# Reordering vector and scalar work at four stage entries of a two-block network kernel

**Trace summary.** One profiled execution on the slowest core, in us unless ns is written; L12 is line 12 of the kernel. 1 busy time (PEld: TensorE's weight loads), 2 busy tenths in 40 slices (PEclk: granted clock), 3 DMA queues, 4 the chain that ended last, 5 costly groups with the idle time before them and its releaser, 6 DMA issues.

```text
span 1746.5 us, 24655 instructions
## 1 busy us (share of the span) xinstructions
PE 1695.5 (97%) x8729; PEld 1380.8 (79%) x8729; DVE 1016.4 (58%) x1600; ACT 842.5 (48%) x1472; POOL 701.0 (40%) x795
## 2 busy tenths in 40 slices
PE   8999999989999999999989999999999999999998
PEld 6877777757786667878878888888888888888887
DVE  5578685687458855376658657877634443222222
ACT  5465665786366654356532345565423331313131
POOL 2634445426442014411123432324345455555554
PEclk9999999999999999999999999999999999999999
DMA  7362624223231002201048521112133223333333
GB/s 223 109 193 77 189 85 121 86 84 85 77 90 45 17 20 81 61 25 37 25 154 256 180 61 37 49 49 61 49 97 97 84 85 97 97 96 96 96 97 109
DMA packets 217151, 160.55 MB, mean 92 GB/s; under 512 B 8334, under 2 KB 190615, under 8 KB 217047
## 3 DMA queue, kind: packets, MB, share of 16 engines
q1 hardware_dynamic: 201758, 125.50, 25.0%
q10 hardware_dynamic: 15288, 33.66, 5.8%
HBM read 156.98 MB, written 2.16 MB: 91 GB/s over the span
## 4 chain that ended last, share of the span: by engine, by line
PE 65%; issue 12%; DVE 8%; ACT 7%; POOL 7%; DMA 1%; ACTq 0%; POOLq 0%; DVEq 0%; SPq 0%
PE ps L665 14%; PE ps L669 14%; PE ps L666 14%; POOL wl L615 7%; PE ps L3184 3%; PE ps L3182 3%; PE ps L3181 3%; PE ps L2238 2%; PE ps L2220 1%; PE ps L1685 1%; ACT wh L628 1%; PE ps L1653 1%; PE ps L2777 1%; PE ps L2227 1%; PE ps L2743 1%
## 5 line engine op out<-in xcount | busy, mean ns | idle before, releaser
L615 POOL TENSOR_TENSOR wl<-raw,wh 128x256 fp32r<-128x256 f32 (+1 forms) x775 | 677.6, 905 | 985.8 <-ACT wh L628 985.8
L665 PE MATMUL ps<-ah,wh 128*128 128x512 f32 (+1 forms) x1144 | 457.2, 400 | 8.3 <-DVE al L793 2.2
L669 PE MATMUL ps<-ah,wl 128*128 128x512 f32 (+1 forms) x1144 | 446.7, 390 | 0.2
L666 PE MATMUL ps<-al,wh 128*128 128x512 f32 (+1 forms) x1144 | 445.7, 390 | 0.0
L628 ACT ACTIVATE wh<-raw 128x1024 fp32r<-128x1024 f32 (+1 forms) x220 | 230.6, 1049 | 299.2 <-PE ps L669 153.3
L665 PEld LDWEIGHTS ps<-ah,wh 128*128 128x128 f32 (+1 forms) x1144 | 213.6, 187 | 62.5 <-issue 8.6
L669 PEld LDWEIGHTS ps<-ah,wl 128*128 128x128 f32 (+1 forms) x1144 | 213.4, 187 | 49.2 <-POOL wl L615 1.9
L666 PEld LDWEIGHTS ps<-al,wh 128*128 128x128 f32 (+1 forms) x1144 | 213.7, 187 | 43.8 <-issue 1.7
L665 PE MATMUL ps<-bh,wh 128*128 128x512 f32 (+1 forms) x332 | 134.1, 404 | 8.1 <-DVE merged L2639 2.8
L669 PE MATMUL ps<-bh,wl 128*128 128x512 f32 (+1 forms) x332 | 130.8, 394 | 0.8 <-POOL wl L615 0.7
L666 PE MATMUL ps<-bl,wh 128*128 128x512 f32 (+1 forms) x332 | 130.0, 392 | 0.0
(11 more groups left out here) (470 smaller groups left out, 2965.4 us busy)
## 6 DMA issues: line engine op xcount, KB each, us to landing
raw<-w_mlp SPq DMA_DIRECT2D x64, 512.0 KB, 3.9
raw<-w_in SPq DMA_DIRECT2D x52, 512.0 KB, 3.8
raw<-ssm_w_in SPq DMA_DIRECT2D x40, 512.0 KB, 3.9
ada_late<-w_ada ACTq DMA_DIRECT2D x16, 1024.0 KB, 7.0
ada_raw<-w_ada ACTq DMA_DIRECT2D x16, 512.0 KB, 4.7
cum_rows<-cum_saved ACTq DMA_DIRECT2D x16, 512.0 KB, 3.9
raw<-ssm_w_out SPq DMA_DIRECT2D x16, 512.0 KB, 3.4
raw<-mla_w_in SPq DMA_DIRECT2D x11, 512.0 KB, 4.0
```

Of the source, the lines that this page charges most:

```text
L615: nc.gpsimd.tensor_tensor(wl[:, s, part], raw[:, s, part], wh[:, s, part].bitcast(F32), ALU.subtract).then_inc(lo_ready, LOW_PIECES * (par ...
L665: nc.tensor.matmul(dst, w_hi[k], x_hi[k], start=k == 0, stop=False)
L666: nc.tensor.matmul(dst, w_hi[k], x_lo[k], start=False, stop=False)
L669: ins = nc.tensor.matmul(dst, w_lo[k], x_hi[k], start=False, stop=k == n - 1)
```

**Starting point.**

| what | before |
|---|---|
| time, median of 3 (lowest to highest) | 1749.3 us (1748.59 to 1751.31) |
| time of the profiled execution | 1748.29 us |
| its span | 1746.5 us |
| PE busy | 1695.5 us (97%) |
| DVE busy | 1016.4 us (58%) |
| ACT busy | 842.5 us (48%) |
| POOL busy | 701.0 us (40%) |
| granted TensorE clock, share of full speed | 0.998 |

**Reference program.**

```python
def first_block(...):
    h = x
    for l in range(DEPTH):                        # layer 0: mixer, layer 1: latent attention
        hn = rms_norm(h, g_pre[l])
        if l < N_A_LAYERS:
            h = h + mamba2_mixer(hn, ...)
        else:
            shared_kv = mla_shared_kv(h, ...)     # its own norm of the same h
            h = h + mla_mixer(hn, ...)            # softmax over earlier tokens, 16 heads
    return rms_norm(h, g_final)

def hybrid_layer(x, ctx, mod_x, mod_c, ...):
    sh1, sc1, gt1, sh2, sc2, gt2 = mod_x          # from silu(c) @ w_ada + b_ada
    hx = modulate(rms_norm_2(x, norm1), sh1, sc1)
    hc = modulate(rms_norm_2(ctx, norm1), mod_c[0], mod_c[1])
    ...                                           # q, k, v and gates from hx @ w_in and hc @ w_in
    attn_x = gqa_attention(qx, [kx, kc], [vx, vc])            # 8 heads, softmax over 768 keys
    gla_x = gla_output(...)
    x = x + gt1 * ((sigmoid(ga) * (attn_x @ w_br_attn) + sigmoid(gg) * (gla_x @ w_br_gla)) @ w_out)
    return x + gt2 * sq_relu_mlp(modulate(rms_norm_2(x, norm2), sh2, sc2), w_mlp1, w_mlp2)
```

**Change tried.** In the order of the program:

- In the mixer's last group, output sums and gates of the head pairs are taken in another order (`heads`), and in the group before it the second half of one output is added before the third convolution instead of behind it.
- In latent attention, the scores of a tile wait for the exponentials of the tiles whose bank they overwrite, not for all four of the head before.
- At the entry of latent attention, ACT makes the root of the mean square and the context's squares ahead of the 8 scaled inputs for keys and values (`gained_high`), and DVE makes their low parts behind the second unit's result.
- `sums_clear` of the last norm stands ahead of the last head pair's gate.
- In grouped attention, the first maximum stands ahead of the turn of the second query, and `low_q` ahead of the scaling of a score tile.
- `branch_a`'s first product has a bank of its own (3) and waits for the low part of each head as it comes to it; the high part of a weight for it is made before the last head's.
- In `branch_a` DVE does the late modulation behind the product of each step instead of ahead of it, in steps of 2, 2, 2, 2, 3, 3, 2, 0.

```diff
--- before.py
+++ after.py
@@ -90,6 +90,7 @@
 LATE_BLOCKS = 6 * DC // ADA_W - CTX_BLOCKS
 LATE_KS = DC // 2
 LATE_STEPS = (2,) * DC
+LATE_BEHIND = (2, 2, 2, 2, 3, 3, 2, 0)
 
 
 def _gla_fills():
@@ -1453,15 +1454,12 @@
                     c = c.rearrange("p (k n) -> p k n", k=2)
                     nc.vector.tensor_tensor(z, z, cb, ALU.mult)
                     nc.vector.tensor_tensor(c, c, late_c, ALU.mult).then_inc(sem("mix_ready"), 1)
-                    if g == GROUPS - 1 and h in (3, 5):
-                        output("ssm", GROUPS - 2, 10, 2, ((h - 3) // 2,))
+                    if g == GROUPS - 1 and h == 3:
+                        output("ssm", GROUPS - 2, 10, 2, (0,))
+                    if h % 2 and h >= 3:
+                        take((h - 3) // 2)
                     if g == GROUPS - 1 and h == 5:
-                        take_y(1)
-                    elif g == GROUPS - 1 and h == 7:
-                        take_gate(1)
-                        take(2)
-                    elif h % 2 and h >= 3:
-                        take((h - 3) // 2)
+                        output("ssm", GROUPS - 2, 10, 2, (1,))
                     if g < CTX_BLOCKS // 2:
                         modulate(GH * g + h)
                     elif g == CTX_BLOCKS // 2 and h < 7:
@@ -1529,8 +1527,11 @@
                 convolve("ssm", g, g + 1, 1)
                 if g < GROUPS - 2:
                     output("ssm", g, 10, 0, (0,))
+                if g == GROUPS - 2:
+                    output("ssm", g, 10, 0, (1,))
                 convolve("ssm", g, g + 1, 2)
-                output("ssm", g, 10, 0, (1,))
+                if g < GROUPS - 2:
+                    output("ssm", g, 10, 0, (1,))
                 convolve("ssm", g, g + 1, 3)
                 if g < CTX_BLOCKS // 2:
                     take_modulation(g)
@@ -1644,11 +1645,13 @@
                 pe.wait_ge(sem("k_taken"), h + 1)
                 pe.wait_ge(sem("q_taken"), h + 1)
                 pe.wait_ge(sem("q_roped"), h + 1)
-                if h:
-                    pe.wait_ge(sem("exp_done"), h * TT)
-                else:
+                if h == 0:
                     pe.wait_ge(sem("padded"), 2)
                 for t in range(TT):
+                    if h and t:
+                        pe.wait_ge(sem("exp_done"), (h - 1) * TT + t + 1)
+                    elif h:
+                        pe.wait_ge(sem("exp_done"), (h - 1) * TT + 2)
                     b, at_ = SCORE_AT[t]
                     nc.tensor.matmul(bank(b)[:, at_:at_ + SEEN[t]], query(h, slice(0, P))[:, t * P:(t + 1) * P],
                                      keys[h % 2][:, h // 2, 0:SEEN[t]], start=True, stop=False)
@@ -1744,12 +1747,12 @@
                 act.wait_ge(unit_done, unit("mla_in", 0, n) + 1 + CREDIT)
                 split_ahead(act, "mla_in", 0, n)
 
+            next_split(0)
+            norm_rstd_of(act, "mla", D, dst=x_rstd)
+            norm_squares(act, "ctx", chunk(ctx_f), CTX, count=DC)
+            next_split(1)
             for j in range(DC):
                 gained_high(act, bh, j, V_GKV)
-            next_split(0)
-            norm_rstd_of(act, "mla", D, dst=x_rstd)
-            next_split(1)
-            norm_squares(act, "ctx", chunk(ctx_f), CTX, count=DC)
             next_split(2)
             norm_rstd_of(act, "ctx", D, CTX)
             norm_high(act, "ctx", chunk(ch), lambda j: mod[:, j, 1:2], CTX, count=DC // 2)
@@ -1869,8 +1872,6 @@
 
         def dve_mla(dve):
             dve.sem_inc(norm_v_ready, 2 * DC)
-            for j in range(DC):
-                gained_low(dve, bh, bl, j, V_GKV, DC + j)
 
             def take_in(n):
 
@@ -1912,10 +1913,13 @@
                          chunk(ch, half * (DC // 2)), chunk(cl, half * (DC // 2)), lambda j: mod[:, half * (DC // 2) + j, 1:2], CTX,
                          at_=half * (DC // 2), count=DC // 2)
 
-            for n in range(4):
-                take_in(n)
-                if n == 1:
-                    sum_ctx()
+            take_in(0)
+            sum_ctx()
+            take_in(1)
+            for j in range(DC):
+                gained_low(dve, bh, bl, j, V_GKV, DC + j)
+            take_in(2)
+            take_in(3)
             norm_ctx(0)
             take_in(4)
             norm_ctx(1)
@@ -2019,10 +2023,10 @@
                     elif j < 3:
                         rope_q(u, 2 * j - 2)
                         rope_q(u, 2 * j - 1)
+            sums_clear(dve, "final", 2)
             gate(MH // 2 - 1)
             gate_low(MH // 2 - 1)
             head_tables(dve)
-            sums_clear(dve, "final", 2)
             with trips(dve, UNITS["mla_out"][2]) as i:
                 for n in range(2):
                     dve.wait_ge(unit_done, unit("mla_out", i, n) + 1 + CREDIT)
@@ -2393,6 +2397,7 @@
                     split_ahead(act, "gqa", 0, q_unit(j + 1))
                 if t == 3:
                     stack_high(j)
+            split_ahead(act, "branch_a", 0, 0)
             high(QH - 1)
             done(act, 4)
 
@@ -2495,8 +2500,8 @@
             turn_k(1)
             low_k(0)
             turned_k(1)
+            top(0)
             turn_q(1)
-            top(0)
             scale_k(1)
             scale(0)
             for n in range(NQ):
@@ -2505,6 +2510,8 @@
                     low(j - 1)
                 if n + 1 < NQ:
                     top(n + 1)
+                if t == 2 and j + 1 < QH:
+                    low_q(j + 1)
                 if n + 1 < NQ:
                     scale(n + 1)
                 if t == 0 and j + 1 < QH:
@@ -2513,8 +2520,6 @@
                     low_k(1)
                 if t == 1 and j + 1 < QH:
                     scale_q(j + 1)
-                if t == 2 and j + 1 < QH:
-                    low_q(j + 1)
                 if t == 3 and j + 2 < QH:
                     turn_q(j + 2)
                 if t == 3 and j < QH // 2:
@@ -2529,6 +2534,8 @@
 
         LATE_DONE = [sum(LATE_STEPS[:i]) // 2 for i in range(DC)]
 
+        ENTRY_BANK = 3
+
         def pe_branch(pe, name):
 
             def late_sums(block):
@@ -2551,6 +2558,10 @@
                         continue
                     x = ((ah, al), (bh, bl))[n]
                     unit_ready(pe, name, i, n)
+                    if name == "branch_a" and i == 0:
+                        head_low = lambda k: pe.wait_ge(acc_free[1], ACC0["gqa"][1] + 2 + k + 1)
+                        project(bank(ENTRY_BANK), name, n, chunk(bh), chunk(bl), DC, P, before=head_low).then_inc(unit_done, 1)
+                        continue
                     pe.wait_ge(acc_free[n], i + (ACC0[name][n] + 1))
                     if name == "branch_g" and i == 0 and n == 0:
                         project(bank(0), name, 0, chunk(ah), chunk(al), DC, P, ks=range(0, DC // 2))
@@ -2583,7 +2594,8 @@
                 act.wait_ge(unit_done, i * 2 + (unit(name, 0, 0) + 1 + CREDIT))
                 act.wait_ge(taken, i + AHEAD)
                 nc.scalar.activation(branch_gate[:], bank(0), ACT.Sigmoid).then_inc(acc_free[0], 1)
-                split_ahead(act, name, i, 0)
+                if name == "branch_g" or i:
+                    split_ahead(act, name, i, 0)
                 if name == "branch_a" and LATE_STEPS[i]:
                     load_late(act, late + 2)
                 act.wait_ge(unit_done, i * 2 + (unit(name, 0, 1) + 1 + CREDIT))
@@ -2629,20 +2641,19 @@
                 ins_.then_inc(sem("ada_used"), 1)
 
             for i in range(DC):
-                if first:
-                    for m in range(late, late + LATE_STEPS[i]):
-                        modulate_late(m)
-                    late += LATE_STEPS[i]
                 dve.wait_ge(unit_done, i * 2 + (unit(name, 0, 1) + 1 + CREDIT))
                 dve.wait_ge(acc_free[0], i + (ACC0[name][0] + 2))
                 if first:
-                    nc.vector.tensor_tensor(merged[:, i], bank(1), branch_gate[:], ALU.mult).then_inc(acc_free[1], 1)
+                    nc.vector.tensor_tensor(merged[:, i], bank(1 if i else ENTRY_BANK), branch_gate[:], ALU.mult).then_inc(acc_free[1], 1)
                 else:
                     dve.wait_ge(taken, i + AHEAD)
                     nc.vector.tensor_tensor(branch_prod[:], bank(1), branch_gate[:], ALU.mult).then_inc(acc_free[1], 1)
                 dve.wait_ge(acc_free[1], i + (ACC0[name][1] + 2))
                 if first:
                     dve.sem_inc(taken, 1)
+                    for m in range(late, late + LATE_BEHIND[i]):
+                        modulate_late(m)
+                    late += LATE_BEHIND[i]
                 else:
                     nc.vector.tensor_tensor(merged[:, i], merged[:, i], branch_prod[:], ALU.add).then_inc(taken, 1)
                     if i:
```

**Outcome.** The kernel now needs 0.66% less time.

| what | before | after |
|---|---|---|
| time, median (lowest to highest) | 1748.96 us (1748.59 to 1751.31, 4 runs) | 1737.76 us (1737.22 to 1738.79, 4 runs) |
| ratio of times, 95% interval | 1 | 0.9934 [0.9921, 0.9948] |
| profiled execution, its span | 1748.29, 1746.5 us | 1737.22, 1735.4 us |
| PE busy | 1695.5 us | 1692.2 us |
| PE idle in the span | 51.0 us | 43.2 us |

The kernel is 11.2 us faster (1748.96 - 1737.76). The forecast was 1741.0 us in a range of 1736.0 to 1747.0. Most lines of the kernel after have numbers that are 1 to 12 higher than before; some of the mixer's are 2 lower.

The account below looks back on a forecast made before the run. TensorE was taken to bound the kernel, idling 51.0 us of a 1746.5 us span. Savings of 2.8 + 1.5 + 1.4 + 2.0 + 0.7 + 1.0 = 9.4 us, less about 1 us, gave 8.3 us and 1741.0 us, range 1736.0 to 1747.0.

Parts of the forecast that it names:

- single waits of TensorE: Whole kernel: the change adds no arithmetic and reorders vector and scalar work, so it can win or lose only these.
- sum of 9.4 us: Whole kernel: the counted savings, 2.8 + 1.5 + 1.4 + 2.0 + 0.7 + 1.0 us.
- about 1 us for new waits: Whole kernel: about 1 us of the savings was expected to reappear as other waits, leaving 8.3 us.
- 2.8 us for the first product: Branch stage entry: TensorE's wait while the vector engine first does two late modulations, all 2.8 us counted as saved.
- 1.5 us for the last head's low part: Branch entry: the first product's wait goes when asked for chunk by chunk, seven chunks of work ahead; 1.5 us.
- behind the product they have the time of two units to finish: Branch entry: the two late modulations fit behind the product, so all 2.8 us of the wait were counted.
- 1.4 us wait for the first result: Latent entry: TensorE's third unit stops waiting once the root precedes the eight scaled inputs; 1.4 us.
- first probabilities and low query together: Grouped attention: probabilities (1.6 us) earlier by one query turn, low query (2.1 us) by one scaling; 2.0 of 3.7 us.
- Output projection: Output projection: the earlier clearing saves about 0.7 us of 2.2 us of waits.
- Mixer: Mixer: about 1.0 us saved of the 2.0 us wait for its output.
- The way to a slower time: Vector order, branch or mixer: a bank held longer than a unit stops TensorE several us, about 1754 us; slower, chance 0.05.

**Why the prediction was right, and where its terms were off.**

The forecast, 8.3 us faster, was right in direction and range; 11.2 us were measured. Its reading, that the change wins by single waits of TensorE, holds for most of it: the idle time of TensorE in the span fell by 7.8 us, from 51.0 to 43.2 us, with the same matmuls in the same order. The other 3.3 us are TensorE's busy time (1695.5 to 1692.2 us): there the profile counts the run-out of the matmul ahead of a wait, so that at the low query 2.1 us of idle time were worth 2.5 us, and there it counts matmuls at a lower clock, which are no wait. That the sum of 9.4 us, less about 1 us for new waits, came so near is in part luck: 2.4 us that it had not counted came beside 1.0 us that did not come and 2.3 us of new waits at one place.

**The main cause** is three places where a vector or scalar engine did work that could wait ahead of a result that TensorE was waiting for: two late modulations ahead of the first product (branch entry, together with a wait for all of the last head's low part and one for a weight), the eight scaled inputs ahead of the root (latent entry), and the scaling of a score tile ahead of the query's low part (grouped attention). With the branch entry alone put back the kernel took 1742.6 us against 1737.76 us (4.8 us); with the latent entry alone put back 1740.31 us (2.5 us); with the low part of the query alone put back, its 2.1 us of waits came back and shifted TensorE by 2.5 us (the kernel took 1743.56 us, the rest of it at a lower clock). With all three put back it took 1746.92 us, beside 1750.12 us for the kernel before on that chip.

**Branch entry: the wait right, its surroundings not.** The forecast counted 2.8 us for the first product and 1.5 us for the last head's low part. TensorE gained 3.1 and 1.8 us there. It also gained two things that were not in the sum: 0.9 us for the weights of the unit behind the first product, whose high part ACT now makes before the last head's, and 1.5 us because no matmul there ran at the lower clock. It lost 2.3 us to a wait that the forecast had ruled out with "behind the product they have the time of two units to finish": the two units behind the first product lasted from 894.2 to 905.3 us, but the two modulations, whose weights landed at 896.0 us, took 10.1 us, to 906.1 us, and TensorE stood 0.91 us before their sums, and 0.97 us at the last ones. That is the step that failed; the forecast's allowance of about 1 us for new waits covers less than half of it. The parts are not independent: with the first product put back into the old bank and its next weight made late, the kernel lost 1.6 us by the starts of its matmuls (1.4 us by its time, 1739.13 us) where the modulation stayed moved, and 0.7 us (1.2 us by the times, 1742.6 against 1741.36 us) where the modulation was put back as well.

**Latent entry: sized too low.** The forecast counted the 1.4 us wait for the first result. The context's squares moved up too, and a second wait of 0.6 us, for their sum, went with it; the steps are 1.66 and 0.89 us. The eight scaled inputs, moved behind, stopped nothing.

**Grouped attention: sized too low, and put on the wrong item.** Of 3.7 us the forecast took 2.0 for first probabilities and low query together. The low query gave its whole 2.5 us. The first probabilities came 1.08 us earlier, and 0.84 us of that was lost just before: the second query is now turned behind the first maximum, and the wait for that turn grew from 0.4 to 1.2 us.

**Output projection: as counted.** 0.7 us were forecast, 0.7 us came. No run had the earlier clearing alone put back, so this rests on the step between the two traces.

**Mixer: nothing, where 1.0 us was counted.** The 2.0 us wait for its output went, and the next thing that TensorE needs, an operand that ACT makes, was not earlier. TensorE's waits from 300 to 400 us, before and after, the lines that differ (waiting line <- releaser, us in total, times, longest us):

```profile
PE ps L665 <- DVE resid L1505: 2.0, 1, 2.0
...
PE ps L981 <- DVE norm_sq L1477: 1.4, 1, 1.4
```

```profile
PE ps L936 <- ACT xs L1115: 2.1, 1, 2.1
```

TensorE runs 2.16 us ahead for a dozen matmuls and gives 2.10 us back. The 1.4 us in front of the norm went as well, but its matmul started at 383.17 us before and at 383.15 us after: only the matmuls ahead of it ended later, at a mean granted clock of 0.79 from 376 to 384 us instead of 1.00. The same in the latent heads, which the forecast left out of its sum: the scores no longer wait for the exponentials (1.9 us before), and the waits for turned probabilities grew from 4.3 to 7.7 us.

**The way to a slower time**, a bank held longer than a unit lasts, did not come, but by a narrow margin. Behind the fifth and the sixth product DVE does three modulations each. It read the seventh product only from 970.82 to 971.50 us, though TensorE's matmuls on it ended at 965.6 us; TensorE needed that bank at 971.81 us, 0.3 us later. From the timeline of DVE after:

```profile
961.34 9.57 DVE L2638 SCALAR_TENSOR_TENSOR mod_late<-ada_late,c_act,mod_late 128x512 f32<-128x512 f32 x7
970.82 0.68 DVE L2647 TENSOR_TENSOR merged<-ps,branch_gate 128x512 f32<-128x512 f32 x1
```

DVE went on without a pause of more than 0.22 us until the last pair was done at 979.1 us, so the steps of three also have a part in the 0.97 us that TensorE stood for the last sums.

**What to carry to other kernels.**

On a kernel in which TensorE is 97% busy, list its waits and ask of each which engine's last instruction ended it and what that engine did just before; work that nobody needs soon, standing ahead of that instruction, is time that a reorder returns (here 2.5 to 4.8 us a place). A wait taken away counts only if the next thing on TensorE's list is ready too: check the releaser of the matmul behind it, as the mixer's 2.16 us and the heads' scores show. Work moved behind a result needs its longest duration, not its usual one, to fit in the time that it is given.

**What the runs showed of the hardware.**

**A vector instruction of the late modulation that starts while GpSimd makes a weight's low part stands until that is done.** An operation of the late modulation takes 0.75 us as a rule. The line in the kernel after (count, then duration least, median, most, in ns):

```profile
L2638 DVE SCALAR_TENSOR_TENSOR mod_late<-ada_late,c_act,mod_late x56: 750/752/2906, 898.4 to 978.4; 128x512 f32<-128x512 f32 x56
```

The timeline of the kernel after, from 903.25 to 905.5 us, has one of the long ones:

```profile
903.19 2.38 POOL L616 TENSOR_TENSOR wl<-raw,wh 128x1024 fp32r<-128x1024 f32 x1 [5.09 <-ACT wh L629]
903.22 2.91 DVE L2638 SCALAR_TENSOR_TENSOR mod_late<-ada_late,c_act,mod_late 128x512 f32<-128x512 f32 x1
```

GpSimd begins to make the low part of a weight at 903.19 us; the vector instruction that comes 0.03 us later takes 2.91 us instead of 0.75, and ends 0.56 us after GpSimd. The other way round the vector instruction loses nothing: one that began at 954.98 us, 0.08 us ahead of GpSimd's, took 0.75 us, and GpSimd's then took 2.93 us instead of 2.38. The pair of modulations behind the first product met GpSimd twice (its opening operation, at 895.98 us, took 2.41 us instead of 0.49) and lasted 10.1 us; the pair that met it once (with the modulation alone put back) lasted 7.85 us, and one that met it twice, the first time with only 1.07 us of GpSimd's instruction left (with the whole branch entry put back), 8.85 us. Without one of its two meetings, which cost about 2 us each, the pair behind the first product would have ended before TensorE asked for its sums, where it stood 0.91 us; that is worked out from these durations, no run leaves a meeting out. The Trainium skill, "SBUF — State Buffer", section "Who interferes with whom", says that a vector instruction with two inputs in SBUF contends with a GpSimd instruction that reads SBUF; its section "SBUF: two separate sides" says that whichever of the two starts first holds what they share for the whole instruction and that the other blocks fully. The two rows above agree, to the 0.2 us by which the vector instruction ends sooner after GpSimd than its own 0.75 us.

**The clock of TensorE falls for a few microseconds in different places from run to run.** In the kernel before, at the branch entry (window, its length, busy time of PE, PEld, DVE, ACT and POOL with instructions, then the granted clock, the DMA share and GB/s):

```profile
908.00:911.00 3.00, 0.88 (x4) 0.38 (x2) 2.89 (x5) 0.00 (x0) 0.00 (x0) 1.00 1.05 285
911.00:916.00 5.00, 4.29 (x13) 3.46 (x14) 4.74 (x5) 1.55 (x2) 2.59 (x1) 0.66 0.94 312
916.00:920.00 4.00, 4.00 (x23) 3.48 (x22) 3.79 (x6) 1.04 (x1) 0.02 (x1) 1.00 0.68 197
```

TensorE worked 0.88 of 3.0 us, and then 13 matmuls went through in 5.0 us at a mean granted clock of 0.66 (part of it at 1.2 GHz, the rest at 2.4), where 23 go through in 4.0 us at 1.00. After the change the matmuls of this place run at 1.00, and 1.5 us of the gain is that. But the change did not end the drops: one lies in the mixer after it, where a wait that was there anyway took it up. One and the same kernel took 1739.02 us in a run at a mean clock of 1.000 and 1743.3 to 1743.9 us in runs at 0.995 to 0.997, more than most of the parts of this change are worth. So a change of two or three microseconds is better judged by the starts of the same matmuls in two traces than by the median of a few times.
